# First layer's SiLU: one Silu activation in place, instead of tanh and a product of VectorE

### What does this kernel compute?

```python
def _mlstm_branch(x, w_in, conv_w, conv_b, w_q, w_k, w_v, b_i, b_f, norm_g, skip, w_out):
    proj = x @ w_in
    xm = proj[..., :E_A]
    z = proj[..., E_A:2 * E_A]
    o_pre = proj[..., 2 * E_A:3 * E_A]
    ...
    xc = jax.nn.silu(_causal_dwconv(xm, conv_w, conv_b))
    ...
    q = jnp.einsum("bshc,hcd->bshd", xch, w_q).astype(jnp.float32) * (DK_A ** -0.5)
    k = jnp.einsum("bshc,hcd->bshd", xch, w_k).astype(jnp.float32)
    v = jnp.einsum("bshc,hcv->bshv", xmh, w_v).astype(jnp.float32)
    h = _mlstm_chunkwise(q, k, v, i_pre, jax.nn.log_sigmoid(f_pre))
    ...
    hb = (jax.nn.sigmoid(o_pre.astype(jnp.float32)) * hn).astype(x.dtype) + skip * xc
    return (hb * jax.nn.silu(z)) @ w_out
```

### Which lines change?

ScalarE applies Silu to z and to the convolution's result in place. VectorE's products, the second buffers and their semaphores go, z's third and fourth piece move from the following head's first half into the head's own second half, and at the end of that half the table of Exp is loaded again. The factors of 0.5 in the constants change with it, since Silu has none. VectorE's other hunks, left out here, only drop `gate_out_z` calls.

```diff
--- before.py
+++ after.py
@@ -533,12 +533,10 @@
         in_c21 = sem("in_c21")
         in_c22 = sem("in_c22")
         in_c12 = sem("in_c12")
-        z_tanh = sem("z_tanh")
-        z_gated = sem("z_gated")
+        z_made = [sem("z_made0"), sem("z_made1")]
         o_tanh = sem("o_tanh")
         conv_first = sem("conv_first")
         conv_ready = sem("conv_ready")
-        conv_tanh = sem("conv_tanh")
         xc_ready = sem("xc_ready")
...
@@ -1225,25 +1223,18 @@
                 h, kind = p // 3, p % 3
                 act.wait_ge(in_prod, t + 1)
                 if kind == O_OF:
-                    act.wait_ge(z_gated, 4 * h + 4)
+                    if h:
+                        act.wait_ge(*h_stored(h - 1, 5))
                     ins = act.activation(in_target(p, 0, 1), wide[:, p % 2, :], ACT.Tanh, scale=0.5)
                 else:
                     ins = act.activation(in_target(p, 0, 1), wide[:, p % 2, :], ACT.Copy)
                 ins.then_inc(in_c12, 1)
 
-            def tanh_z(h, n):
-
-                ready, value, (j, m) = ((in_c11, 3 * h + 2, (0, 0)), (in_c22, 3 * h + 2, (1, 1)), (in_c21, 3 * h + 2, (1, 0)),
-                                        (in_c12, 3 * h + 2, (0, 1)))[n]
-                act.wait_ge(ready, value)
-                if n >= 2:
-                    act.wait_ge(z_gated, 4 * h + n - 1)
-                elif n and h:
-                    act.wait_ge(*h_stored(h - 1, 5))
-                elif h:
-                    act.wait_ge(z_gated, 4 * h - 1)
-                dst = o_buf[:, 0, half(1)] if n % 2 else z_gate[:, :]
-                act.activation(dst, z_buf[:, j, half(m)], ACT.Tanh, scale=0.5).then_inc(z_tanh, 1)
+            def silu_z(h, n):
+
+                ready, (j, m) = ((in_c11, (0, 0)), (in_c22, (1, 1)), (in_c21, (1, 0)), (in_c12, (0, 1)))[n]
+                act.wait_ge(ready, 3 * h + 2)
+                act.activation(z_buf[:, j, half(m)], z_buf[:, j, half(m)], ACT.Silu).then_inc(z_made[n // 2], 1)
 
             def tanh_o(h, n):
 
@@ -1262,16 +1253,16 @@
                                scale=cols[:, COL_W + 3 * ET + 2 * h + j:COL_W + 3 * ET + 2 * h + j + 1],
                                bias=cols[:, COL_B + 2 * h + j:COL_B + 2 * h + j + 1]).then_inc(conv_first, 1)
 
-            def tanh_conv(h, j):
+            def silu_conv(h, j):
                 act.wait_ge(conv_ready, 2 * h + 2 - j)
+                act.activation(xc_at(h, j), xc_at(h, j), ACT.Silu).then_inc(xc_ready, 1)
+
+            def high_xc(h, j):
+                act.wait_ge(xc_ready, 2 * h + 2 - j)
                 if h:
                     act.wait_ge(turn_full, 4 * h)
                 else:
                     act.wait_ge(in_lo, AT_A[1, QUARTER + 3] + 1)
-                act.activation(conv_t[:, j, :], xc_at(h, j), ACT.Tanh).then_inc(conv_tanh, 1)
-
-            def high_xc(h, j):
-                act.wait_ge(xc_ready, 2 * h + 2 - j)
                 act.activation(xc_hi[:, j, :], xc_at(h, j), ACT.Copy).then_inc(xc_high, 1)
 
             def skip_term(h, j):
@@ -1377,7 +1368,7 @@
                 gate(act.activation(f_abs, f_abs, ACT.Exp, scale=-1.0))
                 gate(act.activation(f_abs, f_abs, ACT.Ln, bias=1.0))
                 assert n[0] == ACT_LN
-                act.preload_act_table(ACT.Tanh)
+                act.preload_act_table(ACT.Exp)
 
             def gate_weights():
                 act.wait_ge(gate_vec, VEC_ROWS)
@@ -1396,8 +1387,6 @@
                 decay(h - 1, 2)
                 round_s(h - 1, 1)
                 take_num(h - 1, 0)
-                tanh_z(h - 1, 2)
-                tanh_z(h - 1, 3)
                 weighted_k(h - 1, 2)
                 tanh_o(h - 1, 1)
                 decay(h - 1, 3)
@@ -1455,21 +1444,24 @@
                 in_high(x + 18)
                 in_snapshot(3 * h + 2, 1)
                 first_tap(h, 0)
-                tanh_z(h, 0)
-                tanh_z(h, 1)
-                tanh_conv(h, 1)
+                silu_z(h, 0)
+                silu_z(h, 1)
+                silu_conv(h, 1)
                 in_high(x + 19)
                 in_high(x + 20)
+                silu_z(h, 2)
+                high_xc(h, 1)
                 in_snapshot(3 * h + 2, 6)
                 in_upper_right(3 * h + 1)
                 high_xm(h, 0)
                 high_xm(h, 1)
-                tanh_conv(h, 0)
-                high_xc(h, 1)
+                silu_conv(h, 0)
                 skip_term(h, 1)
                 high_xc(h, 0)
                 in_high(x + 21)
                 skip_term(h, 0)
+                silu_z(h, 3)
+                act.preload_act_table(ACT.Exp)
 
             def next_head(h):
 
@@ -1515,9 +1507,7 @@
                 weighted_k(last, 0)
                 round_v(last, 0)
                 tanh_o(last, 0)
-                tanh_z(last, 2)
                 decay(last, 1)
-                tanh_z(last, 3)
                 round_s(last, 1)
                 take_num(last, 0)
                 weighted_k(last, 1)
@@ -1618,13 +1608,17 @@
             in_copy(1, 1, 1)
             operand_hi(17)
             in_snapshot(2, 1)
-            tanh_z(0, 0)
+            silu_z(0, 0)
             in_high(11)
             in_high(12)
-            tanh_conv(0, 1)
-            tanh_z(0, 1)
-            tanh_conv(0, 0)
+            silu_conv(0, 1)
+            silu_z(0, 1)
+            silu_conv(0, 0)
+            silu_z(0, 2)
+            in_copy(1, 0, 1)
+            silu_z(0, 3)
             in_high(13)
+            act.preload_act_table(ACT.Exp)
             high_xm(0, 0)
             in_snapshot(2, 6)
             high_xm(0, 1)
@@ -1635,7 +1629,6 @@
             high_xc(0, 1)
             high_xc(0, 0)
             skip_term(0, 0)
-            in_copy(1, 0, 1)
             in_high(15)
             take_v(0, 0)
             take_v(0, 1)
@@ -1977,14 +1970,6 @@
                 dst = in_target(p, j, n)
                 dve.tensor_tensor(dst, wide[:, at, :], dst, op).then_inc(done, 1)
 
-            def gate_out_z(h, n):
-
-                j, m = ((0, 0), (1, 1), (1, 0), (0, 1))[n]
-                dve.wait_ge(z_tanh, 4 * h + n + 1)
-                t = o_buf[:, 0, half(1)] if n % 2 else z_gate[:, :]
-                dve.scalar_tensor_tensor(out=z_buf[:, j, half(m)], in0=t, scalar=1.0, in1=z_buf[:, j, half(m)],
-                                         op0=ALU.add, op1=ALU.mult).then_inc(z_gated, 1)
-
             def tap(h, j, i):
 
                 w = HALO - i
@@ -1997,11 +1982,6 @@
                     step(ins)
                 else:
                     ins.then_inc(conv_ready, 1)
-
-            def gate_conv(h, j):
-                dve.wait_ge(conv_tanh, 2 * h + 2 - j)
-                dve.scalar_tensor_tensor(out=xc_at(h, j), in0=conv_t[:, j, :], scalar=1.0, in1=xc_at(h, j),
-                                         op0=ALU.add, op1=ALU.mult).then_inc(xc_ready, 1)
 
             def low_xc(h, j):
                 dve.wait_ge(xc_high, 2 * h + 2 - j)
@@ -2096,7 +2076,7 @@
                 part = (slice(None), m % 2, half(m // 2))
                 ready, value = ((o_tanh, 3 * h + 1), (o_tanh, 3 * h + 3), (in_c12, 3 * h + 3), (o_tanh, 3 * h + 2))[m]
                 dve.wait_ge(ready, value)
-                dve.wait_ge(z_gated, 4 * h + (1, 3, 4, 2)[m])
+                dve.wait_ge(z_made[(0, 1, 1, 0)[m]], 2 * h + (1, 1, 2, 2)[m])
                 dve.scalar_tensor_tensor(out=o_buf[part], in0=o_buf[part], scalar=1.0, in1=z_buf[part],
                                          op0=ALU.add, op1=ALU.mult).then_inc(y_ready, 1)
 
@@ -2139,8 +2119,7 @@
             def scale_columns():
                 dve.wait_ge(const_set, CONST_SETS)
                 dve.wait_ge(cols_in, 16)
-                for a, b, f in ((COL_W, COL_G, 0.5), (COL_G, COL_SKIP, 0.25), (COL_SKIP, COL_SCALE, 0.5),
-                                (COL_SCALE, COL_LNG, 0.5)):
+                for a, b, f in ((COL_G, COL_SKIP, 0.5), (COL_SCALE, COL_LNG, 0.5)):
                     step(dve.tensor_scalar(cols[:, a:b], cols[:, a:b], f, None, ALU.mult))
                 assert steps[0] == VEC_START
 
...
@@ -2288,10 +2265,8 @@
                 tap(h, 0, 2)
                 tap(h, 0, 3)
                 h_difference(h - 1, 4)
-                gate_conv(h, 1)
                 low_xm(h, 0)
                 low_qkv(h)
-                gate_conv(h, 0)
                 low_xm(h, 1)
                 low_xc(h, 1)
                 low_xc(h, 0)
@@ -2300,12 +2275,10 @@
 
                 x = AT_A[3 * h + 2, 1] - 14
                 in_join(3 * h + 2, 2)
-                gate_out_z(h, 0)
                 low_v(h, 0)
                 low_v(h, 1)
                 in_low(x + 21)
                 in_low(x + 22)
-                gate_out_z(h, 1)
                 in_low(x + 23)
                 weighted_q(h)
                 weighted_s(h, 0)
@@ -2328,7 +2301,6 @@
 
                 last = HEADS - 1
                 in_join(PAIRS_A - 1, 2)
-                gate_out_z(last, 0)
```

(13 more changed lines are left out.)

### Where does the old version spend its time?

One profiled execution on the slowest core, in us unless ns is written; L12 is line 12 of the kernel. 1 busy time (PEld: TensorE's weight loads), 2 busy tenths in 40 slices (PEclk: granted clock), 3 DMA queues, 4 the chain that ended last, 5 costly groups with the idle time before them and its releaser, 6 DMA issues.

```text
span 1386.5 us, 19098 instructions
## 1 busy us (share of the span) xinstructions
PE 1374.8 (99%) x6602; PEld 1150.8 (83%) x6602; DVE 1155.4 (83%) x1891; ACT 754.4 (54%) x1318; POOL 147.5 (11%) x246
## 2 busy tenths in 40 slices
PE   9999999999999999999999999999999999999997
PEld 7888888888888888888888888888888888888886
DVE  6989899898998989899874446797888888889976
ACT  5775766657576674757733436564333333336340
POOL 1001011010201101010000001001111111100021
PEclk9999999999999999999999999999999999999999
DMA  6115344262534426245497767434666555699651
GB/s 235 49 39 145 97 123 112 72 182 54 140 96 118 118 76 172 65 137 180 138 334 244 221 190 226 129 118 112 168 159 165 156 135 157 180 298 324 215 198 76
DMA packets 103809, 213.44 MB, mean 154 GB/s; under 512 B 11010, under 2 KB 27906, under 8 KB 102562
## 3 DMA queue, kind: packets, MB, share of 16 engines
q1 hardware_dynamic: 90914, 178.66, 38.7%
q0 software_dynamic: 12800, 33.56, 13.0%
HBM read 170.11 MB, written 75.63 MB: 177 GB/s over the span
## 4 chain that ended last, share of the span: by engine, by line
PE 94%; DVE 3%; ACT 1%; DMA 1%; issue 1%; POOL 0%; DVEq 0%; SPq 0%; ACTq 0%; POOLq 0%
PE wide L2935 20%; PE wide L2937 20%; PE wide L2936 20%; PE ps_state L2935 3%; PE ps_state L2937 3%; PE ps_state L2936 3%; PE ps_inter L2936 2%; PE ps_inter L2935 2%; PE ps_inter L2937 2%; PE ps_intra L3114 2%; PE ps_intra L2937 2%; PE ps_intra L2935 2%; PE ps_s L2935 2%; PE ps_s L2936 2%; PE ps_s L2937 2%; PE ps_intra L2936 2%
## 5 line engine op out<-in xcount | busy, mean ns | idle before, releaser
L2936 PE MATMUL wide<-xa,inb 128*128 128x512 f32 x576 | 224.7, 390 | 0.0
L2935 PE MATMUL wide<-xb,inb 128*128 128x512 f32 x472 | 189.5, 402 | 0.7 <-DVE inb L1941 0.5
L2937 PE MATMUL wide<-xb,inb 128*128 128x512 f32 x472 | 184.3, 391 | 0.0
L2936 PEld LDWEIGHTS wide<-xa,inb 128*128 128x128 f32 x576 | 108.4, 188 | 20.2
L2936 PE MATMUL wide<-xa,blk 128*128 128x512 f32 x320 | 124.5, 389 | 0.0
L2937 PEld LDWEIGHTS wide<-xb,inb 128*128 128x128 f32 x472 | 88.6, 188 | 19.2
L2935 PEld LDWEIGHTS wide<-xb,inb 128*128 128x128 f32 x472 | 88.8, 188 | 18.5 <-issue 0.8
L2935 PE MATMUL wide<-xb,blk 128*128 128x512 f32 x256 | 99.7, 389 | 0.0
L2937 PE MATMUL wide<-xb,blk 128*128 128x512 f32 x256 | 99.6, 389 | 0.0
L1860 ACT ACTIVATE wy<-wy_raw 128x1024 fp32r<-128x1024 f32 x56 | 59.4, 1062 | 61.0 <-DMA wy_raw<-y_block 60.7
L2935 PE MATMUL wide<-xa,inb 128*128 128x512 f32 x208 | 83.2, 400 | 0.7 <-DVE inb L1941 0.7
(11 more groups left out here) (439 smaller groups left out, 3951.3 us busy)
## 6 DMA issues: line engine op xcount, KB each, us to landing
in_raw<-in_w_in SPq DMA_DIRECT2D x45, 512.0 KB, 4.2
wy_raw<-y_block SPq DMA_DIRECT2D x56, 256.0 KB, 4.2
mw_raw<-h_block SPq DMA_DIRECT2D x53, 256.0 KB, 3.3
m_sum<-in_w_out POOLq DMA_DIRECT2D x48, 256.0 KB, 4.3
h_block<-f_buf SPq DMA_DIRECT2D x48, 256.0 KB, 3.5
w_sum<-in_pool_w_out POOLq DMA_DIRECT2D x48, 256.0 KB, 4.3
a_raw<-in_pool_w_z SPq DMA_DIRECT2D x16, 512.0 KB, 3.7
a_raw<-folded SPq DMA_DIRECT2D x16, 512.0 KB, 4.6
```

The source lines that it names most:

```text
L2935: pe.matmul(dst, a[0], b[0], start=first, stop=False, skip_group_check=more)
L2936: pe.matmul(dst, a[0], b[1], start=False, stop=False, skip_group_check=more)
L2937: return pe.matmul(dst, a[1], b[0], start=False, stop=last, skip_group_check=more)
```

### How long did it take before?

| what | value |
|---|---|
| median of the timed runs | 1388.66 us |
| the profiled execution | 1388.29 us, span 1386.5 us |
| TensorE matmul busy | 1374.8 us (99%), 6602 matmuls |
| VectorE busy | 1155.4 us (83%) |
| ScalarE busy | 754.4 us (54%) |
| GpSimd busy | 147.5 us (11%) |
| window 120 to 200 us, busy | TensorE 80.00, VectorE 72.80, ScalarE 52.18 us |
| what TensorE waited for, whole run | VectorE 1.8 us (4 times), GpSimd 1.5 us (once), ScalarE 0.3 us (once) |
| granted TensorE clock | 1.00 in every stretch |

### Did it help?

Run time stayed within half a per cent, up by 0.45%.

The changed kernel took 1394.57 us (median of 15 runs, 1391.90 to 1398.95); the kernel before, timed beside it, took 1387.21 us (1386.50 to 1393.14). The ratio is 1.0045, with a 95% interval from 1.0032 to 1.0059: slower by 6.2 us (0.0045 x 1387.21). The profiled execution of the changed kernel took 1398.1 us, near the slow end of its runs, so its trace shows somewhat more than the median.

A forecast was written before the change was run, and what follows sets the result against it. The prediction took TensorE, busy for 99% of the span, to bound the kernel. A net stall of 0 to 2 us against up to 1 us of waits given back made 1388.7 + 0.5 = 1389.2 us, range 1386 to 1394.

The forecast's parts named there:

- VectorE's removed work is worth at most 2 us: Whole run: TensorE's waits total 3.6 us, 1.8 us from VectorE, so removing 42.2 us of products returns at most about 2 us.
- The waits of TensorE on VectorE's low part of the weights: TensorE's two largest waits caused by VectorE, on the low part of the next weights, 1.2 us.
- A Silu lasts as long as a tanh, and each head pays two loads: ScalarE, all eight heads: 48 activations last as long as tanh did; 16 added table loads of 1.283 us take 20.5 us.
- the net stall is 0 to 2 us: First head: xm's rounding comes about 3 us later, using up 1 us before the values; up to 1 us of waits returns.
- the delay disappears behind the ring of four weights: Steady heads: ScalarE rounds the next weights 1 to 2 us later, but a ring of four operands shields TensorE.
- The sum: Whole kernel: 0.5 us added to 1388.7 us, giving 1389.2 us.
- The alternative that I gave the smaller chance: Every head: two loads make TensorE wait some 1 us for operands or values, 1397 us; slower by over 0.5% had 8%.
- within 0.5%: Whole kernel: the changed time stays within 0.5% of the time before, chance 89%.

### Why was the prediction wrong on its size and right on its frame?

The main cause of the measured slowdown is the 16 table loads that Silu brings to ScalarE. With tanh in Silu's place, and so without the loads and with all else as changed, the kernel took 1389.98 us, 1.0006 of the time before (0.9997 to 1.0016), where the changed kernel is at 1.0045 (1.0032 to 1.0059). With nothing but the 16 loads put into the kernel before, it took 1397.45 us, 1.0063 (1.0047 to 1.0080).

- **TensorE bounds the kernel, so VectorE's removed work is worth at most 2 us: right.** VectorE lost 42.2 us of products. In the kernel that has neither them nor the loads, no gain shows (1.0006, 0.9997 to 1.0016, with the cost of the new order in it). The waits of TensorE on VectorE's low part of the weights, which I named as what could come back, stayed at 1.1 us. They could not shrink: both, at 7.6 and 64.15 us before, come ahead of VectorE's first removed product, at 65.13 us.
- **A Silu lasts as long as a tanh, and each head pays two loads: right.** 621 ns for a piece of z and 1046 ns for one of the convolution, 16 loads of 1283 ns, 20.6 us. The Trainium skill ("ScalarE: Activation LUTs", section "What ACT_TABLE_LOAD costs") says that an ACTIVATE runs at the same rate for every function; the trace agrees, with 621 ns for a Silu and 620 and 621 ns for a tanh of the same size. The section gives about 1283 ns for the load, as measured here, and a further drain of about 1380 ns. No such drain shows here: between the starts of the same two activations around the first load (the o eviction at 57.83 us, the first Silu at 59.74 us) lie 1.91 us, and 0.49 us without the load, so that a load cost 1.42 us.
- **In the first head the net stall is 0 to 2 us: too small, and tied to the wrong instruction.** I followed the rounding of xm to the values, and it did come about 3 us later (67.92 instead of 65.01 us). But TensorE had already stopped 2.6 us for an eviction of o that stands behind that rounding in ScalarE's list and frees a PSUM bank. Without the loads 1.1 us of this wait stays, because z's later pieces and a copy were moved ahead; the second load makes the rest, and the first goes into idle time that ScalarE had. Moving the eviction and the rounding ahead of them gave back only about 1.5 us (1393.20 us, 1.0034), which is not clear of the noise, as a wait of 1.7 us on xc took the place. With the loads kept in the first head alone the kernel took 1392.74 us, 1.0027, so the first head's loads cost about 2.9 us (0.0027 less 0.0006, times 1388), more than the 1.5 us by which they lengthen the wait (from 1.1 to 2.6 us).
- **In the later heads the delay disappears behind the ring of four weights: this step failed.** It holds for the weights: VectorE waits 1.3 us for a rounded one in six of the seven later heads, and TensorE not at all. But ScalarE's list also has the eviction of v behind the second load, and there is no ring: the key's banks are those that v leaves. TensorE waited for v's low part in three heads, 0.8, 0.7 and 0.6 us, and with the loads kept in the first head alone these waits are gone. By the times the later heads' loads cost about 2.5 us (0.0045 less 0.0027, times 1388). The alternative that I gave the smaller chance, a wait in every head and 1397 us, had the mechanism, in three of seven heads.
- **The sum.** 0.8 us of order, less whatever the missing products give back, 2.9 us of loads in the first head and 2.5 us in the later ones make 6.2 us, where I had put 0.5 us. The first term is uncertain by about 1.4 us on either side, and the other two, as differences of two such ratios, by some 2.1 and 2.5 us, so the split is approximate; that there is a slowdown, and that it falls to 1.0016 at most without the loads, is clear of the noise. The ratio lies within 0.5%, as I held most likely, but the median of 1394.57 us lies 0.6 us above the upper end of my range.
- **What I left out: a long wait can cost twice.** In one profile a wait of 2.1 us, in another the 2.6 us of the first head, was followed by a granted clock of 0.50 (1.2 GHz) instead of 1.00 (2.4 GHz), in which the matmuls of 512 columns started 0.43 us apart instead of 0.23 us; by the start of the values this had cost 1.2 us more than in a profile with the same wait and no fall. In the kernel before the profile shows no fall until its last product has started. Over all runs the mean granted clock was 0.9984 before (27 runs), 0.9986 with neither loads nor products, 0.9979 for the changed kernel and 0.9975 with the loads in the first head alone. A fall like those in the profiles lowers the mean by about 0.0012, an estimate (1.7 us of full clock lost in 1396). So this fits a fall in most runs of the kernel with the first head's loads, and would make up the 1.4 us between its cost and its wait; in the runs without a profile that is not shown.

Two things stay open: how much the missing products earn back once the loads are paid, and why the weight transfer at 213 us took 6.74 us in the profile of the changed kernel (4.2 us for the same one before and 4.7 us without the loads). It makes up 2.1 us of that profile's waits, and a wait of 0.5 to 0.8 us at the same place, about 219 us, is in two of the other profiles with loads in every head.

### What carries over to other kernels?

A function that saves another engine's work but sits in another table set costs two loads per switch there and back, and a load delays everything behind it in ScalarE's list, not only what needs the function. The Trainium skill's rule in "ScalarE: Activation LUTs", section "Table sets: the hidden batching unit", to batch activations by set, is what the 16 loads speak for; the busy share (54% here) does not tell whether there is room for them. Before putting a delay on an in-order engine, list the evictions behind it that free PSUM banks: here a ring of four operands hid a delay of 1.3 us, and a bank did not.

### What was not expected of the hardware?

The clock fell behind a wait of 2.1 us of TensorE in the profile of the changed kernel, and behind one of 2.6 us in that of the kernel with the loads in the first head alone. It did not fall behind the 2.6 us wait in the first head of the changed kernel, with the same instructions ahead of it. The Trainium skill ("TensorE: Matmul & The Clock Gate", section "Part 1: The HAM clock gate") has the clock at 1.2 GHz after idle time, and calls the number of slow matmuls at a kernel's start variable from run to run. These profiles show the 1.2 GHz behind idle time, and a like variation in the middle of a kernel.

A repeated load of the table that is already there lasts the same 1283 ns as one that switches the set: the kernel before with added loads shows `ACT_TABLE_LOAD x7 | 9.0, 1283` at either of its two places in the later heads.
